# Sums of squares of the head norms: two one-pass products in place of one fp32 product

## What was changed

The fp32 product of the squares is replaced by two products of the one-pass type (F32R): one of the squares rounded (a new Square by ScalarE, from the copy of the bank), one of what the rounding left (a new subtraction by VectorE, step square_rest, written in place of the fp32 squares). The matrix of ones is copied once to the one-pass type. The diff, cut to its core:

```diff
@@ -118,6 +118,7 @@
         at = end + 0.5
         if r.gain is not None:
             at = end + 1.5
+            put(at - 0.7, "square_rest", rope=r)
             put(at, "head_norm", rope=r)
             put(at + 0.4, "head_root", rope=r)
             at += 2.3 if end == ends[0] + 1 else 0
...
@@ -234,7 +235,7 @@
             if s.use in ("normed", "plain"):
                 s.rope.n, s.rope.tile = num["rope"](), s.tile
             if s.use == "normed":
-                s.rope.sq = num["sq"]()
+                s.rope.sq, s.rope.square = num["sq"](), num["square"]()
             if s.use == "value":
                 s.earlier_turn, last["value_tile"] = last["value_turn"], s.tile
             if s.use == "swish":
...
@@ -647,10 +648,13 @@
         bhi = sb("bhi", [P, 12, SEQ], F32R, one_scope)
         blo = sb("blo", [P, 12, SEQ], F32R, one_scope)
         h = sb("h", [P, KT, SEQ], scope=one_scope)
-        sb("room", [P, 3 * P], scope=one_scope)
+        sq_hi = sb("sq_hi", [P, SEQ], F32R, one_scope)
         gw = [gw0, gw1]
         mhi, mlo = bhi[:, 0:KT], blo[:, 0:KT]
-        sq = sb("sq", [P, 2, SEQ], scope=one_scope)
+        turn = ExitStack()
+        sq = sb("sq", [P, 2, SEQ], scope=turn)
+        turn.close()
+        sq_lo = sb("sq_lo", [P, 2, SEQ], F32R, one_scope)
         root = sb("root", [P, 2, SEQ], scope=one_scope)
         rawb = sb("rawb", [P, 2, SEQ], scope=one_scope)
         vst = rawb
...
@@ -661,6 +665,7 @@
         negmax = sb("negmax", [P, 4], scope=one_scope)
         sums = sb("sums", [P, 4], scope=one_scope)
         inv = sb("inv", [P, 4], scope=one_scope)
+        halves_rounded = sb("halves_rounded", [P, P], F32R, one_scope)
 
         first_scope = ExitStack()
         prow = sb("prow", [P, P], scope=first_scope)
...
@@ -1269,10 +1275,12 @@
                                 small_products()
                     elif step.name == "head_norm":
                         r = step.rope
-                        pe.wait_ge(sq_ready, r.sq + 1)
+                        pe.wait_ge(halves_made, 1)
+                        pe.wait_ge(square_lo, r.square + 1)
                         bank_wait(pe, aux_free, r.sum_aux)
-                        pe.matmul(ps[:, AUX + r.sum_aux % 2], mats[:, 0, :], sq[:, r.sq % 2], start=True, stop=True)\
-                            .then_inc(sq_used, 1)
+                        out = ps[:, AUX + r.sum_aux % 2]
+                        pe.matmul(out, halves_rounded[:, :], sq_hi[:, :], start=True, stop=False)
+                        pe.matmul(out, halves_rounded[:, :], sq_lo[:, r.sq % 2], start=False, stop=True).then_inc(sq_used, 1)
                     elif step.name == "value_turn":
                         bank_done(pe, bank_evac, step.tile)
                         if step.turn:
...
@@ -1828,6 +1836,8 @@
                 return act.activation(*operands, ACT.Sigmoid, **more)
 
             weight_hi(0)
+            act.wait_ge(mats_in, 16)
+            act.activation(halves_rounded[:, :], mats[:, 0, :], ACT.Copy).then_inc(halves_made, 1)
             act.wait_ge(par_turned, 2)
             act.activation(par[:, :], ps[:, TURN, 0:P], ACT.Copy).then_inc(par_ready, 1)
             act.activation(small[:, 0:16], ps[:, SCORE, 0:16], ACT.Exp).then_inc(small_exp, 1)
...
@@ -2006,6 +2016,11 @@
                             act.activation(rawb[:, r.n % 2], bank, ACT.Copy,
                                            scale=1.0 if r.normed else step.scale)\
                                 .then_inc(bank_evac[step.tile % 2], 1)
+                            if r.normed:
+                                bank_done(act, bank_evac, step.tile)
+                                if r.sq > 1:
+                                    act.wait_ge(sq_used, r.sq)
+                                act.activation(sq_hi[:, :], rawb[:, r.n % 2], ACT.Square).then_inc(square_hi, 1)
                             if step.chunk == 0:
                                 lambdas()
                         elif step.use == "value":
...
@@ -2580,6 +2595,12 @@
                         dve.wait_ge(swish_ready, step.swish + 1)
                         dve.tensor_tensor(gateb[:, step.hd % 2], gateb[:, step.hd % 2], ps[:, step.tile % 2], ALU.mult)\
                             .then_inc(bank_evac[step.tile % 2], 1)
+                    elif step.name == "square_rest":
+                        r = step.rope
+                        dve.wait_ge(sq_ready, r.sq + 1)
+                        dve.wait_ge(square_hi, r.square + 1)
+                        dve.tensor_tensor(sq_lo[:, r.sq % 2], sq[:, r.sq % 2], sq_hi[:, :].bitcast(F32), ALU.subtract)\
+                            .then_inc(square_lo, 1)
                     elif step.name == "head_scale":
                         r = step.rope
                         bank_done(dve, bank_evac, r.tile)
```

More of the change, by code:

```diff
@@ L512, in __init__ @@
         num = self.num = {k: Seq() for k in (
-            "max head chunk tile rope sq value swish aux root normed rot turn decay unit pair w attend final_sq "
+            "max head chunk tile rope sq square value swish aux root normed rot turn decay unit pair w attend final_sq "
             "conv_in conv_done conv_normed ring y key_rope mla_rope mla_peak query_round key_round mla_turned mla_att mla_out mid "
@@ L826, in build @@
         fourier_even = sem("fourier_even")
+        square_hi, square_lo, halves_made = sem("square_hi"), sem("square_lo"), sem("halves_made")
         key_rope, context_turned, context_kept = sem("key_rope"), sem("context_turned"), sem("context_kept")
```

## The computation

```python
def rms_norm(x, gain, eps=NORM_EPS):
    xf = x.astype(jnp.float32)
    y = xf * lax.rsqrt(jnp.mean(xf * xf, axis=-1, keepdims=True) + eps)
    return (y * gain.astype(jnp.float32)).astype(x.dtype)
...
def first_block(...):
    for l in range(DEPTH):
        u = rms_norm(h, attn_norm[l])
        proj = jnp.einsum('bsd,dc->bsc', u, w_in[l])
        (dq, dk, dv, rq, rk, rv, rg, gq, gk, gv, gate_logits) = split_cols(proj, IN_SPLITS)
        # dq, dk (4 heads of two 64-wide maps) and gq (8 heads), gk (2 heads):
        # rms_norm over 64 channels, rotation, then attention over 512 positions
...
```

## Baseline

| what | before |
|---|---|
| time, median of 3 (range) | 3541.96 us (3541.74 to 3544.67) |
| span of the profiled execution | 3539.4 us |
| TensorE busy | 3448.1 us (97%) |
| VectorE busy | 1745.3 us (49%) |
| ScalarE busy | 1376.9 us (39%) |
| TensorE busy in 80 to 180 us, in 180 to 330 us | 93.12 of 100 us, 142.11 of 150 us |
| granted TensorE clock in those stretches | 1.00 |

### Profiler output for the unedited kernel

How to read it: one execution, slowest core, us unless ns; L and a number is a source line. 1 busy time by engine, 2 the same in 40 slices (tenths; PEclk the granted TensorE clock), 3 DMA queues, 4 the chain that set the end, 5 groups by cost and what they waited for, 6 DMA issues and landing times.

```text
span 3539.4 us, 47123 instructions
## 1 busy us (share of the span) xinstructions
PE 3448.1 (97%) x17897; PEld 2712.7 (77%) x17897; DVE 1745.3 (49%) x2520; ACT 1376.9 (39%) x2048; POOL 6.2 (0%) x13
## 2 busy tenths in 40 slices
PE   8999999999999999999999999999999999999999
PEld 6565788788875657888888876688888886579998
DVE  6675434443466754344444657643323356844444
ACT  5554323322245643233222334532313334543334
POOL 0000000000000000000000000000000000000000
PEclk9999999999999999999999999999999999999999
DMA  4121233555531212335555210022222222023332
GB/s 131 52 62 57 83 96 110 148 156 153 149 105 53 65 51 81 99 112 155 153 178 157 84 56 3 8 60 62 63 61 64 61 76 71 4 60 94 92 94 89
DMA packets 577230, 310.27 MB, mean 88 GB/s; under 512 B 28400, under 2 KB 569024, under 8 KB 577088
## 3 DMA queue, kind: packets, MB, share of 16 engines
q1 hardware_dynamic: 576816, 308.18, 30.2%
q10 hardware_dynamic: 272, 0.13, 0.0%
HBM read 297.26 MB, written 2.10 MB: 85 GB/s over the span
## 4 chain that ended last, share of the span: by engine, by line
PE 90%; DVE 6%; ACT 3%; issue 1%; DMA 0%; SPq 0%; DVEq 0%; ACTq 0%
PE ps L1130 14%; PE ps L1132 14%; PE ps L1131 14%; PE ps L1441 11%; PE ps L1442 11%; PE ps L1443 10%; PE ps L1321 2%; PE ps L1650 2%; PE ps L1290 1%; PE ps L1215 1%; PE ps L1302 1%; PE ps L1583 1%; DVE cacc L2974 1%; PE ps L1318 1%; PE ps L1296 1%
## 5 line engine op out<-in xcount | busy, mean ns | idle before, releaser
L1811 ACT ACTIVATE whi<-wraw 128x1024 fp32r<-128x1024 f32 x448 | 470.6, 1052 | 541.9 <-DMA wraw<-in_w_mlp 244.8
L1130 PE MATMUL ps<-uhi,whi 128*128 128x512 f32 (+1 forms) x1456 | 606.3, 416 | 5.7 <-DVE wlo L2452 2.7
L2452 DVE TENSOR_TENSOR wlo<-wraw,whi 128x1024 fp32r<-128x1024 f32 x448 | 546.2, 1220 | 102.5 <-ACT whi L1811 97.1
L1132 PE MATMUL ps<-uhi,wlo 128*128 128x512 f32 (+1 forms) x1456 | 565.3, 388 | 0.0
L1131 PE MATMUL ps<-ulo,whi 128*128 128x512 f32 (+1 forms) x1456 | 564.5, 388 | 0.0
L1441 PE MATMUL ps<-u2hi,whi 128*128 128x512 f32 (+1 forms) x1216 | 388.2, 319 | 3.7 <-DVE wlo L2452 2.5
L1443 PE MATMUL ps<-u2hi,wlo 128*128 128x512 f32 (+1 forms) x1216 | 386.9, 318 | 0.0
L1442 PE MATMUL ps<-u2lo,whi 128*128 128x512 f32 (+1 forms) x1216 | 386.0, 317 | 0.0
L1442 PE MATMUL ps<-ylo,whi 128*128 128x512 f32 (+1 forms) x976 | 344.5, 353 | 0.0
L1441 PE MATMUL ps<-yhi,whi 128*128 128x512 f32 (+1 forms) x976 | 344.3, 353 | 0.0
L1443 PE MATMUL ps<-yhi,wlo 128*128 128x512 f32 (+1 forms) x976 | 342.2, 351 | 0.0
(11 more groups left out here) (338 smaller groups left out, 4597.8 us busy)
## 6 DMA issues: line engine op xcount, KB each, us to landing
wraw<-in_w_in SPq DMA_DIRECT2D x128, 512.0 KB, 3.6
wraw<-in_w_mlp SPq DMA_DIRECT2D x128, 512.0 KB, 3.8
mod_raw<-in_w_mod SPq DMA_DIRECT2D x96, 512.0 KB, 5.0
wraw<-in_w_mlp_in SPq DMA_DIRECT2D x64, 512.0 KB, 4.1
wraw<-in_w_mlp_out SPq DMA_DIRECT2D x64, 512.0 KB, 3.7
wraw<-in_w_branch SPq DMA_DIRECT2D x16, 512.0 KB, 3.4
wraw<-in_w_out SPq DMA_DIRECT2D x16, 512.0 KB, 3.7
wraw<-in_w_o SPq DMA_DIRECT2D x16, 512.0 KB, 3.6
```

Of the source, the lines that this page charges most:

```text
L1130: pe.matmul(bank, whs[:, i], x_hi[:, k], start=(i == 0), stop=False)
L1132: last = pe.matmul(bank, wls[:, i], x_hi[:, k], start=False, stop=(i == n - 1))
L1811: act.activation(whi[:, r], wraw[:, r], ACT.Copy).then_inc(w_hi, 1)
L2452: dve.tensor_tensor(wlo[:, r], wraw[:, r], whi[:, r].bitcast(F32), ALU.subtract).then_inc(w_split, 1)
```

## Measured

The edit cost 0.56% of the run time.

The changed kernel took 3562.39 us (median of 4 runs, 3561.03 to 3564.08) beside 3542.64 us before on the same chip (3541.74 to 3544.67): a ratio of 1.0056, with an interval of 1.0041 to 1.0070. The change made the kernel some 20 us slower. The time lies outside the predicted range, on the side that was held least likely.

The account below looks back on a forecast made before the run. The prediction took TensorE to set the pace around the head norms: 10.4 us saved by cheaper products, less about 6 us of new waits, leaves 4.5 us of gain, so 3537.5 us; range 3531 to 3546 us.

Parts of the forecast that it names:

- the predicted range: Whole kernel: a time of 3531 to 3546 us, around a forecast of 3537.5 us.
- the side that was held least likely: Whole kernel: slower by over 0.2%, chance 0.14, against 0.33 for faster by over 0.2% and 0.53 for within 0.2%.
- two one-pass products cost 0.46 us where the fp32 product costs 0.86 us: TensorE at each head norm: two one-pass products replace the fp32 product of ones and squares, giving back 0.40 us.
- The sum of 10.4 us for 26 norms: TensorE over all head norms: 0.40 us saved at each of 26, before new waits are taken off.
- neither engine with added work: ScalarE (Square, 0.60 us per norm) and VectorE (subtraction, 0.69 us): not full, though both also carry the softmax chain.
- the size of the new waits: New waits from the added Square and subtraction: 0.2 to 0.25 us per norm, about 6 us.
- about 2.7 us of matmuls between the projection's end and the product: Between projection's end and norm's product: about two parts of a projection cover Square and subtraction, mostly just enough.
- The cost was counted as even over the norms: Head norms: new waits put at one rate, 0.2 to 0.25 us per norm, about 6 us.
- The way to the slower side that the prediction named: Some 20 norms among attention units: softmax chain delayed 1.29 us each, 26 us, ending about 3557 us; slower side's chance 0.14.
- The 4.5 us in 5 places: First layer's heads, before the change: TensorE already waits at the turn for VectorE's weights, 4.5 us in all.

## Review

### Why the prediction was wrong

The main cause: TensorE stood 24.7 us in front of the new product, waiting for VectorE's new subtraction, where it had not waited before. With the subtraction still executed but not waited for, the kernel took 3541.2 us instead of 3562.4; with the product and the root that reads it placed one part of a projection (1.37 us of matmuls) later, and nothing else moved, 3545.6 us.

- That two one-pass products cost 0.46 us where the fp32 product costs 0.86 us was right: the trace after shows just that. The sum of 10.4 us for 26 norms was right as TensorE's own saving. With the products alone and none of the added work, the kernel took 3537.7 us, 5 us less than before; best run beside best run it was 8.4 us less (3532.9 against 3541.3).
- The prediction said that neither engine with added work, ScalarE with a Square and VectorE with a subtraction, is full. That was right, and not to the point: the same work off the product's path cost 3.5 us (3541.2 against 3537.7).
- The step that failed was the size of the new waits: "0.2 to 0.25 us per norm, about 6 us", because about 2.7 us of matmuls between the projection's end and the product would mostly cover Square and subtraction. That counted durations, 0.63 and 0.68 us, as if VectorE took the subtraction when its data were ready; had it done so, the cover would have been enough at 24 of the 26 norms, by the starts and ends in the trace. It takes its steps in order: the subtraction began 2.4 us after the rounded squares in the mean, up to 4.9 us, behind rests of weights, rotations and maxima. Measured, the waits are 24.7 us, 0.95 us per norm. The old product depended on ScalarE alone, and the trace before has no wait in front of it; the new one depends on VectorE as well. When the subtraction was moved to the front of VectorE's order, the waits at the product fell to 3.5 us, which shows that its place made it late. The Trainium skill, "Trainium Architecture — The Big Picture", section "Inside one NeuronCore", states that each engine has its own instruction stream and meets the others only through semaphores; here that means that a new semaphore makes TensorE wait for all that VectorE has ahead of the step, at the worst norm 4.9 us of other work.
- The cost was counted as even over the norms, and it is not. With the first three norms of each layer put back the time fell by 10.3 us, half the loss for 6 of 26 norms.
- Left out altogether was the clock: behind four of the long waits it was granted at half for 3.41 us, at most 1.6 us each by the matmuls' distance of 0.43 instead of 0.23 us, 6.3 us in that trace. Filling those waits with idle matmuls kept the clock up there, yet it fell at another wait, and the median stayed at 3561.9 us; with the products alone, where those waits do not exist, one trace had four such stretches in the same stages too. So what makes the clock fall, and how much it costs over many runs, is open.
- The way to the slower side that the prediction named, the chain of the softmax delayed by 26 us, had the sign and nearly the time (3557 us), but that was luck, for the mechanism was another: TensorE's waits for the softmax's weights fell from 11.5 to 7.5 us over the whole run. (The 4.5 us in 5 places that the prediction gave for them in the first layer left out a sixth place, of 2.2 us.) Such a delay came about only when the subtraction was moved to the front of VectorE's order: 33.6 us of such waits, 3587.3 us.

### What to carry to other kernels

When a step of the busiest engine is made cheaper by giving it a new producer, cost the place and not the duration: look up in the trace what the producer's engine does at that moment and how far it is behind its list. Here an engine that is half idle on average was 4.9 us late at the one instruction that counted. If the new step is late, try moving the consumer back behind other work before moving the producer forward: here the first took 17 us off and the second added 25 us, since a producer that is called too early holds up all that stands behind it.

### What the runs showed of the hardware that was not expected

In the trace of the changed kernel, waits of 2.25, 2.47, 4.04 and 2.47 us on TensorE were each followed by 3.41 us at the lower clock, and two waits of 2.05 us were not. The length of the wait alone did not decide it. With idle matmuls put into those four long waits, two waits of 2.09 us at the same norms as the 2.05 us were followed by the lower clock. A wait of 2.2 us at the turn of an attention unit was not, in the trace before; with the first three norms of each layer put back the clock fell in just such a wait of 2.2 us. Nor was the fall bound to the new product: with the subtraction not waited for, three such stretches still stood in or behind waits at other steps. What decides it is not shown.

The runs of one kernel differ by it: with the products alone, ten runs went from 3532.9 us (mean granted clock 0.999) to 3543.6 us (0.996). The before kernel's 25 runs went from 3541.3 us at 0.999 to 3547.9 us at 0.997. So a gain of a few microseconds needs the granted clock of every run beside it.
